# Column sums of squares: chunks added on VectorE before the ones matmuls

## The diff under test

Outside the input projection (and the mixer's first block), VectorE adds the chunks of squares in bf16 before TensorE multiplies with ones. `folded_sums` adds the upper half of the chunks to the lower half and repeats this once: 4 chunks become 1 (`ostat`, blocks 1 to 4), 8 become 2 (`xstat`, `fstat`). In the final norm a chunk is added as it comes, in two groups of four, so that two ones matmuls remain for a block; in the last block the second group keeps its four. `fstat` moves behind one more output chunk of cross-attention in TensorE's list.

```diff
         def ostat(j, half):
-            pe.wait_ge(s_osq, 2 * j + half + 1)
...
+            if j == 0:
+                pe.wait_ge(s_osq, half + 1)
+                sums(b, sqo_a0 if half == 1 else sqo3[half], 4, EB[j][1], s_ost)
+            else:
+                pe.wait_ge(s_oq, 2 * (2 * (j - 1) + half + 1))
+                sums(b, sqo3[half], 1, EB[j][1], s_ost)
...
         def xstat(j):
-            pe.wait_ge(s_xsq, j + 1)
+            pe.wait_ge(s_xq, 2 * j + 2)
...
-            sums(b, sq2, 8, EB[j][1], s_xst)
+            sums(b, sq2, 2, EB[j][1], s_xst)
...
         def fstat(j):
...
-            pe.wait_ge(s_fsq, j + 1)
+            pe.wait_ge(s_fq, 2 * j + 2)
...
-            sums(b, sqf3, 8, n, s_fst)
+            sums(b, sqf3, 2, n, s_fst)
...
-                if oc == 3 and j >= 2:
+                if oc == 4 and j >= 2:
                     fstat(j - 2)
...
         def zstat(j, k):
+            if (j, k) not in zs_no:
+                return
...
+        def folded_sums(sq3, n, done, at):
+
+            w = sq3.shape[1] // 2
+            for k, h in enumerate((w, w // 2)):
+                if k:
+                    dve.wait_ge(done, at + k)
+                v.tensor_tensor(out=sq3[:, 0:h, 0:n], in0=sq3[:, 0:h, 0:n], in1=sq3[:, h:2 * h, 0:n], op=ALU.add).then_inc(done, 1)
...
         finish(N_RD - 1)
         onorm(0, 1)
+        osum(1, 0)
+        osum(1, 1)
         oadd(0, range(0, 2))
         onorm(1, 0)
+        osum(2, 0)
         oadd(0, range(2, 5))
         onorm(1, 1)
+        osum(2, 1)
         oadd(0, range(5, 8))
         onorm(2, 0)
         oadd(1)
+        osum(3, 0)
+        osum(3, 1)
         evac_A()
         onorm(3, 0)
         onorm(3, 1)
         oadd(2)
+        osum(4, 0)
+        osum(4, 1)
         oadd(3)
+        xsum(0)
         onorm(4, 0)
         onorm(4, 1)
         evac_B()
         hq_of(0)
         oadd(4)
+        xsum(1)
         hq_of(1)
         for j in range(NEB + 1):
             if j < NEB:
+                if 2 <= j + 1 < NEB:
+                    xsum(j + 1)
                 for hd in range(3):
                     pnorm(j, hd)
                 if 2 <= j + 1 < NEB:
                     hq_of(j + 1)
                 pnorm(j, 3)
             if j >= 1:
-                xadd(j - 1)
+                xadd(j - 1, range(0, 2))
+                if j >= 2:
+                    fsum(j - 2)
+                xadd(j - 1, range(2, 8))
             if j >= 2:
                 hf_of(j - 2)
...
+            if (q, j) == (1, 1):
+                fsum(NFB - 1)
...
+        def zsum(j, oc):
+
+            k, n = DOWN_ORDER.index(oc), fblk[j][1]
+            if (j, k) not in za_no:
+                return
+            dve.wait_ge(s_zsq, 8 * j + k + 1)
+            if k % 4 > 1:
+                dve.wait_ge(s_zq, za_no[j, k - 1])
+            o = sqz[DOWN_ORDER[4 * (k // 4)]][:, 0:n]
+            v.tensor_tensor(out=o, in0=o, in1=sqz[oc][:, 0:n], op=ALU.add).then_inc(s_zq, 1)
```

More of the change, by code:

```diff
@@ L216, in build_program @@
     s_dg, s_dadd = sem("down_pe"), sem("dadd_dve")
+    s_oq, s_xq, s_fq, s_zq = sem("osqsum_dve"), sem("xsqsum_dve"), sem("fsqsum_dve"), sem("zsqsum_dve")
     s_zsq, s_zst, s_zln, s_zrs, s_z = sem("zsq_act"), sem("zstat_pe"), sem("zln_act"), sem("zrstd_act"), sem("z_dve")
@@ L470, in ps @@
         return bank(bank_no[key], n, c0)
+    zs_made = [(j, k) for j in range(NFB) for k in range(8) if k % 4 == 3 or (j == NFB - 1 and k > 4)]
+    zs_made += [(NFB - 1, 4)]
+    zs_made = sorted(zs_made)
+    zs_no = {jk: m + 1 for m, jk in enumerate(zs_made)}
+    za_made = [(j, k) for j in range(NFB) for k in (1, 2, 3, 5, 6, 7) if (j, k) < (NFB - 1, 4)]
+    za_no = {jk: m + 1 for m, jk in enumerate(za_made)}
     fold_on = ["act" if m % 2 == 0 else "dve" for m in range(16)] + ["dve" if m % 4 == 3 else "act" for m in range(16)]
@@ L689, in ostat @@
         def ostat(j, half):
-            pe.wait_ge(s_osq, 2 * j + half + 1)
             b = bank_no["ost", j, half]
-            sums(b, sqo_a0 if (j, half) == (0, 1) else sqo3[half], 4, EB[j][1], s_ost)
+            if j == 0:
[4 more added lines that the diff above has]
+                sums(b, sqo3[half], 1, EB[j][1], s_ost)
             free[b] = (s_oln, 2 * j + half + 1)
@@ L850, in zstat @@
         def zstat(j, k):
+            if (j, k) not in zs_no:
+                return
             n = fblk[j][1]
             b = bank_no["zst", j]
-            if k == 0:
+            if k == 3:
                 take(b)
-            pe.wait_ge(s_zsq, 8 * j + k + 1)
-            t.matmul(bank(b, n), lhsT=ones, rhs=sqz[DOWN_ORDER[k]][:, 0:n], start=k == 0, stop=k == 7).then_inc(s_zst, 1)
+            if (j, k) in za_no:
+                pe.wait_ge(s_zq, za_no[j, k])
+            else:
+                pe.wait_ge(s_zsq, 8 * j + k + 1)
+            src = sqz[DOWN_ORDER[k - 3 if (j, k) in za_no else k]]
+            t.matmul(bank(b, n), lhsT=ones, rhs=src[:, 0:n], start=k == 3, stop=k == 7).then_inc(s_zst, 1)
             if k == 7:
@@ L1159, in zsquare @@
             f0, n = fblk[j]
-            z = 8 * j + k
-            if z >= 8:
-                act.wait_ge(s_zst, z - 7)
+            if j >= 1:
+                act.wait_ge(s_zst, zs_no[j - 1, 4 * (k // 4) + 3])
             oc = DOWN_ORDER[k]
@@ L1173, in _ @@
                 if j >= 1 and k == 3:
-                    act.wait_ge(s_zst, 8 * j)
+                    act.wait_ge(s_zst, zs_no[j - 1, 7])
                     rstd(("zst", j - 1), fblk[j - 1][1], 1024.0, lnz[j - 1], rsz[j - 1], s_zln, j, s_zrs)
-        act.wait_ge(s_zst, 8 * NFB)
+        act.wait_ge(s_zst, zs_no[NFB - 1, 7])
         rstd(("zst", NFB - 1), fblk[NFB - 1][1], 1024.0, lnz[NFB - 1], rsz[NFB - 1], s_zln, NFB, s_zrs)
@@ L1343, in pnorm, with xadd @@
             v.tensor_tensor(out=p_, in0=p_, in1=rd, op=ALU.mult).then_inc(s_ph, 1)
-        def xadd(j):
+        def xadd(j, ocs):
             e0, n = EB[j]
-            for oc in range(8):
+            for oc in ocs:
                 dve.wait_ge(s_xg, 8 * j + oc + 1)
@@ L1363, in hf_of, with osum, xsum, fsum @@
                             op0=ALU.mult).then_inc(s_hf, 1)
+        def folded_sums(sq3, n, done, at):
[4 more added lines that the diff above has]
+                v.tensor_tensor(out=sq3[:, 0:h, 0:n], in0=sq3[:, 0:h, 0:n], in1=sq3[:, h:2 * h, 0:n], op=ALU.add).then_inc(done, 1)
+        def osum(j, half):
+            dve.wait_ge(s_osq, 2 * j + half + 1)
+            folded_sums(sqo3[half], EB[j][1], s_oq, 2 * (2 * (j - 1) + half))
+        def xsum(j):
+            dve.wait_ge(s_xsq, j + 1)
+            folded_sums(sq2, EB[j][1], s_xq, 2 * j)
+        def fsum(j):
+            dve.wait_ge(s_fsq, j + 1)
+            folded_sums(sqf3, fblk[j][1] + 2, s_fq, 2 * j)
         finish(N_RD - 1)
         onorm(0, 1)
+        osum(1, 0)
+        osum(1, 1)
         oadd(0, range(0, 2))
         onorm(1, 0)
+        osum(2, 0)
         oadd(0, range(2, 5))
         onorm(1, 1)
+        osum(2, 1)
         oadd(0, range(5, 8))
@@ L1425, in _ @@
             v.tensor_tensor(out=o, in0=ps(("down", j, oc), n), in1=o, op=ALU.add).then_inc(s_dadd, 1)
+            if m > NFB:
+                zsum(*down_items[m - 1])
             if j >= 1 and oc == DOWN_ORDER[4]:
```

## The computation

```python
def rms_norm(x, g):
    xf = x.astype(jnp.float32)
    y = xf * lax.rsqrt(jnp.mean(xf * xf, axis=-1, keepdims=True) + EPS)
    return (y * g.astype(jnp.float32)).astype(x.dtype)
...
    mixed = jnp.concatenate([rms_norm(attn, g_attn_out), rms_norm(conv, g_conv_out)], axis=-1)
    return mixed @ w_out
...
        x = x + hybrid_mixer(rms_norm(x, g_mix[l]), ...)
        x = x + memory_cross_attention(rms_norm(x, g_xattn[l]), rms_norm(mem, g_mem[l]), ...)
        x = x + conv_ffn(rms_norm(x, g_ffn[l]), w_up[l], w_ffn_conv[l], b_ffn_conv[l], w_down[l])
    return rms_norm(x, g_final)
```

## Baseline

| what | value |
|---|---|
| time, median of 3 runs | 1115.73 us (lowest 1114.71) |
| the profiled execution's own time | 1112.73 us |
| span of the profiled core (slowest) | 1111.2 us |
| spans of the 8 cores | 1104.0 to 1111.2 us |
| mean granted TensorE clock of the cores | 0.981 to 0.986 |
| TensorE matmuls busy over the span | 1032.3 us (93%) |
| VectorE busy | 650.2 us (59%) |
| ScalarE busy | 564.2 us (51%) |
| TensorE busy, 415 to 1112 us | 678.3 of 697 us |
| VectorE busy, same stretch | 436.1 us |
| the chain of work that ended last: TensorE's share | 81% |

### Profiler output for the unedited kernel

How to read it: one execution, slowest core, us unless ns; L and a number is a source line. 1 busy time by engine, 2 the same in 40 slices (tenths; PEclk the granted TensorE clock), 3 DMA queues, 4 the chain that set the end, 5 groups by cost and what they waited for, 6 DMA issues and landing times.

```text
span 1111.2 us, 20764 instructions; the slowest of 8 cores (1104.0 to 1111.2 us)
## 1 busy us (share of the span) xinstructions
PE 1032.3 (93%) x7560; PEld 596.3 (54%) x7560; DVE 650.2 (59%) x1119; ACT 564.2 (51%) x844; POOL 146.1 (13%) x167
## 2 busy tenths in 40 slices
PE   3898999889998858999999999999999999999995
PEld 1454567555655534655555555555555555555553
DVE  1363312468877746664565798888888887113324
ACT  3334454657665655536554476666666665012111
POOL 0000000000000000000000034444444435000000
PEclk9899999999999989999999999999999999999998
DMA  9585965723120939103000003222222224802324
GB/s 224 146 174 157 212 138 98 156 60 106 31 87 2 153 102 205 73 1 58 1 1 1 1 8 53 38 39 39 38 39 39 38 40 71 139 1 61 62 61 122
DMA packets 53603, 85.39 MB, mean 77 GB/s; under 512 B 28032, under 2 KB 41472, under 8 KB 51456
## 3 DMA queue, kind: packets, MB, share of 16 engines
q0 software_dynamic: 10320, 35.68, 19.7%
q1 hardware_dynamic: 43184, 48.39, 16.1%
HBM read 107.14 MB, written 12.58 MB: 108 GB/s over the span
## 4 chain that ended last, share of the span: by engine, by line
PE 81%; DVE 6%; DMA 5%; ACT 4%; issue 3%; DVEq 0%; ACTq 0%; POOL 0%; POOLq 0%; SPq 0%
PE psall L495 56%; PE psall L867 14%; PE psall L699 5%; PE psall L619 5%; DVE attnT L1268 3%; DMA w_in<-w_in 3%; DMA xs<-xb 1%; PE psall L593 1%; ACT rec L963 1%; DMA wdn<-w_down 1%; ACT rec L965 1%; PE psall L856 1%; DVE t L1225 1%; DVE p L1285 0%; ACT e_sb L980 0%
## 5 line engine op out<-in xcount | busy, mean ns | idle before, releaser
L495 PE MATMUL psall<-hf,wup 128*128 128x412 bf16 (+1 forms) x1760 | 308.3, 336 | 0.1
L495 PEld LDWEIGHTS psall<-hf,wup 128*128 128x128 bf16 x1760 | 170.4, 97 | 137.7 <-issue 0.4
L867 PE MATMUL psall<-act,wdn 128*128 128x410 bf16 (+1 forms) x880 | 158.9, 336 | 0.9 <-DMA wdn<-w_down 0.9
L1505 POOL TENSOR_TENSOR act<-tg,tv 128x410 bf16<-128x410 f32 (+1 forms) x110 | 116.3, 1058 | 313.0 <-ACT tg L1139 312.9
L867 PEld LDWEIGHTS psall<-act,wdn 128*128 128x128 bf16 x880 | 85.7, 97 | 68.8 <-issue 1.2
L1151 ACT ACTIVATE tv<-psall,vecs 128x410 f32<-128x410 f32 (+1 forms) x110 | 76.2, 692 | 64.4 <-PE psall L495 64.4
L1404 DVE SCALAR_TENSOR_TENSOR tv<-psall,vecs,tv 128x410 f32<-128x410 f32 (+1 forms) x110 | 70.7, 643 | 47.3 <-ACT tv L1151 47.3
L1151 ACT ACTIVATE tg<-psall,vecs 128x410 f32<-128x410 f32 (+1 forms) x110 | 76.1, 692 | 37.8 <-PE psall L495 37.8
L495 PE MATMUL psall<-hown,wb 128*128 128x410 bf16 (+1 forms) x480 | 91.8, 337 | 2.5 <-DVE convT L1233 1.6
L1425 DVE TENSOR_TENSOR xres<-psall,xres 128x410 f32<-128x410 f32 (+1 forms) x40 | 23.3, 583 | 118.3 <-PE psall L867 118.3
L1164 ACT ACTIVATE sqz<-xres 128x410 bf16<-128x410 f32 (+1 forms) x40 | 21.3, 543 | 132.4 <-DVE xres L1425 132.4
(11 more groups left out here) (132 smaller groups left out, 1370.7 us busy)
## 6 DMA issues: line engine op xcount, KB each, us to landing
wup<-w_up POOLq DMA_DIRECT2D x22, 512.0 KB, 6.1
xs<-xb SPq DMA_DIRECT2D x7, 1536.0 KB, 9.5
yT<-xres SPq DMA_DIRECT2D x16, 410.0 KB, 6.1
wdn<-w_down POOLq DMA_DIRECT2D x8, 704.0 KB, 15.1
xres<-xT SPq DMA_DIRECT2D x3, 1640.0 KB, 21.1
xs<-xb SPq DMA_DIRECT2D x4, 1024.0 KB, 7.1
vscr<-vst SPq DMA_DIRECT2D x32, 128.0 KB, 5.3
V<-vscr SPq DMA_DIRECT2D x8, 512.0 KB, 6.6
```

Source lines behind the costliest of these rows:

```text
L495: m = t.matmul(out, lhsT=lhsT, rhs=rhs, start=i == 0, stop=i == len(pairs) - 1)
L867: x = t.matmul(bank(b, n), lhsT=wdn3[oc][:, q, :], rhs=act_of(j, q)[:, 0:n], start=q == 0, stop=q == NPAIR - 1)
L1505: g.tensor_tensor(out=act_of(j, q)[:, 0:n], in0=tg[i % 3][:, 0:n], in1=tv[i % 3][:, 0:n], op=ALU.mult).then_inc(s_ab, 1)
```

## On the chip

Change in run time: +1.7%.

The kernel after took 1135.34 us (median of 4 runs) against 1115.47 us: 1.73% slower, ratio 1.0173 with an interval of 1.014 to 1.0207. One of the four runs of either kernel was far slower than the rest (1160.5 and 1290.6 us), and the ratio and its interval leave it out. So the kernel after is slower beyond the uncertainty of the measurement; whether by over 2% the interval leaves open. The profiled execution took 1133.55 us, its spans are 1122.7 to 1132.0 us, and the mean granted clock of its cores fell from 0.981 to 0.986 down to 0.971 to 0.976.

What follows compares the result with a forecast made beforehand. The prediction took the number of TensorE's matmuls to bound the kernel from the output projection on: 1115.7 - 19.3 (removed matmuls) + 22.5 (stalls) = about 1119 us. It leaned to 1117 us, range 1107 to 1124.

Steps and rivals of the forecast that it cites:

- its sum of 1119 us: Whole kernel: 1115.7 us, less 19.3 us of removed matmuls, plus some 22.5 us of stalls, gives about 1119 us.
- What bounds the kernel, and what a removed matmul is worth: From the output projection on, the number of TensorE's matmuls bounds the kernel; 111 removed at 0.174 us save 19.3 us.
- the 12 us of the forecast: Later cross-attention statistics: VectorE's adds have 12 us of slack, so TensorE does not wait there.
- The length of VectorE's adds: Dependent VectorE adds: 0.9 us for a pair of 820 and 410 columns, 1.65 us for 1,648 and 824.
- That the sums stand in TensorE's way at most of the other places: Outside the final norm and later cross-attention statistics, TensorE stalls while VectorE finishes earlier work and sums; some 22.5 us.
- the sum of waits: TensorE's stalls for VectorE's sums in the output projection, cross-attention and feed-forward statistics: some 22.5 us together.
- the last fstat: Last feed-forward statistic: TensorE stalls 1.6 us.
- The fourth fstat: Feed-forward statistics: stalls were listed for fstat 0, 1, 2 and the last, none for this one.
- the first two sums of the output projection: Start of the output projection: the first two ostat steps lose 4 us together.
- The lean below the sum: Whole kernel: 1117 us predicted, a little below the sum of about 1119, since some waits may overlap.
- The way to the other side: VectorE's order leaves most sums ready; only the output projection's start and two crowded fstat steps stall (10 us): 1106 us.

## Afterwards

### Why the prediction missed

The kernel took 1135.3 us where 1117 was forecast, with a range up to 1124. The main cause of the measured outcome: TensorE, which sets the time from the output projection on, stands 31.3 us waiting for VectorE's sums at 13 places (1.2 us of waits for squares before), and behind these waits it runs seven stretches of 3.4 us at 1.2 GHz, which cost another 10 us; against that stand 19.3 us of removed matmuls. 30.1 + 10 - 19.3 is 20.8 us, and 19.9 was measured. The forecast had 22.5 us of waits and nothing for the clock. Either miss alone carries its sum of 1119 us past the range: 8.8 us more of waits to 1128, 10 us of clock to 1129. With the feed-forward norm's part taken back and six of the other sums (those of the output projection's last two blocks and of cross-attention's first two) set ahead of the last four residual adds of their block the kernel took 1108.3 us, so the remaining removals are a gain once their sums have time.

The statistics are named as in the diff: `ostat` of the output projection, `xstat` of cross-attention, `fstat` of the feed-forward, each with the number of its block of columns.

- **What bounds the kernel, and what a removed matmul is worth: right.** The forecast counted 111 matmuls at 0.174 us, their share of a dense stream and not their own 336 ns. With the final norm's 27 alone the kernel went from 1115.0 to 1109.6 us, and the down projection shrank by 4.7 us, 27 x 0.174. At the later cross-attention statistics, too, nobody waited, though the sums were ready 5 to 10 us ahead and not the 12 us of the forecast.
- **The length of VectorE's adds: right, within 0.06 us a pair.** The forecast had 0.9 us for a pair of 820 and 410 columns and 1.65 us for one of 1,648 and 824; the trace has 0.58 and 0.38 us, and 1.00 and 0.59 us. The Trainium skill gives `tensor_tensor` in "VectorE: DVE Perf Modes", "The perf-mode tier table (the rule you actually need)", a 2x rate and 1,224 ns for 2,048 columns of bf16; the trace agrees, since 0.59 us for 824 and 1.00 us for 1,648 columns lie on a line that comes to about 1.2 us there.
- **That the sums stand in TensorE's way at most of the other places: right.** The forecast had the two half sums behind the last residual add at ostat 3 and 4 (2.6 us each; measured 2.6 and 2.5), behind the residual adds at xstat 0 and 1 (2.3 each; measured 2.6) and fstat 0 and 1 behind the normalized queries (2.9 each; measured 3.3). With the sums of ostat 3 and 4 and xstat 0 and 1 ahead of the last four residual adds, and adds of the same length, these waits were gone and the kernel took 1122.9 us.
- **A step that failed: the sum of waits, 22.5 us for 31.3 measured.** The worst term was the last fstat: 1.6 us forecast, 5.9 measured. 1.6 us is no more than the two adds take. But in VectorE's list the four taps (the convolution's multiply-adds) of the pair before stand ahead of the sum, and they wait for ScalarE's first tap, which stands behind the squares. So VectorE starts on the sum 2.9 us after the squares are ready, and one of the two adds took 0.65 us longer than elsewhere. With the sum set ahead of those taps the wait was 2.4 us. The fourth fstat was put at nothing and waited 1.1 us, since the 4.5 us of another block's normalized input stand ahead of its residual adds; the first two sums of the output projection were 5.7 us instead of 4, and the rest is 0.3 to 0.4 us at each of five places (xstat 0 and 1, fstat 0 to 2).
- **The step that failed outright: the granted clock was left out.** The forecast took every matmul at the dense rate and priced a wait by its length alone. With the waits filled with matmuls whose results are overwritten, 175 more of them, the waits for the sums stay as long and the kernel took 1124.8 us instead of 1135.3, with the mean granted clock of the cores back at 0.981 to 0.987. A hint stood in the trace of the kernel before: TensorE waited 3.3 us, to 419.8 us, for the last squares of the attention half, and the granted clock was 0.50 from 419.1 to 422.5 us. An earlier wait of 5.6 us stood 10.7 us ahead of it, so that this place alone did not show that a single wait of 3 us is enough.
- **The lean below the sum** (1117 for a sum of 1119, as some waits might overlap) went the wrong way. TensorE works through one list, so its waits at different places of it come one after another: taking back the feed-forward norm's part gave 14.5 us, moving the other six sums 12.5 us, and both together 27.0 us.
- **The way to the other side**, 1106 us if only the start of the output projection and two fstat stalled, did not happen: TensorE waited at all 13 places.

### What to carry to other kernels

Work moved from the engine that sets the time to a free one is a gain only where the result is ready when its reader's turn comes: read, for each place, what stands ahead of the new work in the free engine's list, and where those instructions in turn wait. Shares of busy time don't show it; VectorE was busy for 60% here. Price a wait of TensorE with the slower matmuls that may come behind it, and look at the granted clock after the nearest wait of the same kind: here 31 us of waits brought 10 us more.

### What the runs showed of the hardware

The granted clock fell to half behind waits that were short: 2.6 us at ostat 3 and xstat 0 on the slowest core of the kernel after, each followed by 3.4 us at 0.50. The length of a wait does not settle it. Waits as long, at ostat 4 and xstat 1, had none behind them in the same execution. With the last feed-forward sum moved one pair earlier, and all else left, five cores had one behind xstat 1. With the sums of ostat 3 and 4 and xstat 0 and 1 moved ahead of the residual adds, the same wait of 3.33 us at fstat 0 had 6.8 us at half clock behind it on one core and none on another, and the cores spent between 3.4 and 24.8 us at half clock from 424 us to the last matmul. A stretch of 3.4 us made cross-attention 1.7 us longer (133.1 us against 131.4). In that part of the kernel every stretch at half clock was 3.4 or 6.8 us long in all runs. What decides behind which wait the clock falls is left open by these runs. The Trainium skill says in "TensorE: Matmul & The Clock Gate", "What's actually happening", that the gate has these two levels only, and that the place of a change varies from run to run; the trace agrees with both, in windows of 0.50 and 1.00 and in waits of the same length with and without a fall.

In the kernel after, the second add of the last feed-forward sum, of 820 columns, took 1.24 us where the others of that size took 0.58 us. GpSimd multiplied at that moment (1.44 us for a product that else takes 1.06). With the sum moved one pair earlier, ahead of GpSimd's product, both took their usual time. That the two engines slowed each other is an inference from this one place.
